# Decoder layer for a prompt and a sample group: the sample attention's scores, softmax and weighting put in another order among the projections

## The chip, the cores and the metric

The kernel runs on one core of a Trainium2 chip. The metric is device microseconds of one execution. A core has engines that run their own instruction streams and meet at semaphores: TensorE (PE in the rows, with its weight loads as PEld), VectorE (DVE), ScalarE (ACT), GpSimd (POOL) and SyncE (SP), which here issues nearly all transfers.

## The reference, cut to what matters

One layer is computed for a prompt of 1024 tokens and for a sample group of 8 sequences with 4 new tokens each. The part in question is the sample group's window attention: 16 query heads share 4 key/value heads, and each sequence looks at its 128 cached keys and its own 4 new ones.

```python
def _window_attention(q, k, v, q_pos, k_pos, sinks):
    s = jnp.einsum('...qhgd,...khd->...hgqk', q, k, preferred_element_type=jnp.float32) * (HEAD_DIM ** -0.5)
    ...
    m = jnp.maximum(jnp.max(s, axis=-1, keepdims=True), sink)
    p = jnp.exp(s - m)
    denom = jnp.sum(p, axis=-1, keepdims=True) + jnp.exp(sink - m)
    o = jnp.einsum('...hgqk,...khd->...qhgd', p / denom, v.astype(jnp.float32))
```

Around it stand the projection of the normalised tokens (`h @ w_in`), the conditioning `mod = silu(c) @ w_ada + b_ada`, whose parts scale later stages, the prompt's own attention in 128-blocks, a gated recurrence, and a mixture of experts.

## The kernel before

The program is written out by hand, one instruction stream for each engine, with semaphores between them. After the query, key and value projections of all 1056 tokens, TensorE goes through the following, in this order (from line 2246 on):

- `ada_piece(12)` and `(13)`: two pieces of a conditioning product. A piece is one 512 KB slab of `w_ada` (tile `wlate`) times the conditioning vectors. Sixteen pieces add up in PSUM bank 4.
- `first_out(0)`: a projection tile, 352 tokens of one 128-column block of the recurrence's input, in 24 matmuls (8 slices of the model dimension, three products of split operands each).
- `ada_piece(14)` and `(15)`, the last two.
- the scores of the 8 sample sequences, in three PSUM banks (3, 3 and 2 sequences): for each a mask matmul (`mask_s`) and four small ones (`kcx` by `qs`, one for each key/value head). One semaphore step, `s_pe` 1, stands behind all of them.
- `first_out(1)`.
- transposes of the probabilities, twice four sequences: `pS` (the 128 cached keys) and `pZ` (the 4 new ones); the second half of `pS` goes to bank 4, where the conditioning sum was.
- weighting by the values: 4 matmuls `pTn` by `vtok` (new tokens), then 32 matmuls `pTs` by `vc` (cached ones), one key/value head after the other, 8 sequences each. A head's result takes one half of the PSUM partitions: heads 0 and 2 the lower 64, heads 1 and 3 the upper.
- `first_out(2)`, and then round 0 of the prompt's attention (`pe_round(0, True)`): scores `kT` by `qst`, with the remaining conditioning products (`slab(s)`, tile `wslab`) between.

The softmax between scores and transposes is shared: VectorE takes the maxima of the three banks (`mxs`, L1581), makes the negative maxima and sink terms (`ngs`, `sks`), ScalarE does eight exponentials (L1124) and one for the sinks, VectorE adds, inverts, scales all of `pS` in one instruction (L1587) and copies the new tokens' part to `pZ` (L1589). Ahead of that VectorE's `keep_mod(0)` (L1546, L1547) adds bias and scale to the conditioning sum of bank 4, so it waits for piece 15. ScalarE copies the transposed probabilities out of PSUM (`pTs`, `pTn`) and issues the store of the shifted key cache (`kws`). SyncE's loads of the first four `wslab` halves (L630) are guarded by buffer reuse: the third waits for the scores and for the `kws` store, the fourth for the weighted sum. GpSimd stages `qst` for round 0 (L953, L961) once the sample's outputs are written.

Of the kernel before, what the change touches and what calls it, by code (L numbers as in the profile page):

```python
# [51 lines left out]
N_SLAB = 2 * KC  # L52
# [7 lines left out]
PIECES = KC // 2  # L60
# [118 lines left out]
def build(nc, I, O):  # L179
    ctx = ExitStack()  # L180
    with ctx:
# [95 lines left out]
        pS = at("pS", [P, NB, P + NT], tmp0 + 512)  # L277
        pZ = at("pZ", [P, NB * 36], tmp0 + 512 + 1056)
        pTs = at("pTs", [P, NB, P], tmp0 + 512 + 1056 + 288)
        pTn = at("pTn", [NS, NB, P], tmp0 + 512 + 1056 + 288 + 1024)  # L280
        ss0 = tmp0 + 512 + 1056 + 288 + 2048
# [9 lines left out]
        assert u0 + 3 * 1024 + 32 <= wv0  # L291
# [243 lines left out]
        def bc(ap, shape):  # L535
            return ap.broadcast_to(list(shape))
# [56 lines left out]
        def s_bank(q):  # L593

            return (3, 5, 6)[q]

        def number(i, o):

            return N_QK + 12 * i - 3 + o + (3 if isinstance(i, int) and i == 0 and o < 3 else 0)

        @block.sync
        def _(sp):
# [329 lines left out]
        def _(pool):  # L932
# [15 lines left out]
            pool.wait_ge(s_dve, 9)  # L948
            pool.wait_ge(st_kws, 32)
# [69 lines left out]
        def _(act):  # L1019
# [99 lines left out]
            act.wait_ge(ada_kept, PIECES + 1)  # L1119
            store_mod(0)  # L1120

            act.wait_ge(s_dve, 7)
            for b in range(NB):
                act.activation(pS[:, b, :], ps[:, s_bank(b // 3), (b % 3) * (P + NT):(b % 3 + 1) * (P + NT)], ACT.Exp,  # L1124
                               bias=ngs[:, b:b + 1], scale=SCALE, accum_out=sms[:, b:b + 1])
            act.activation(skes[:, :], sks[:, :], ACT.Exp).then_inc(s_act, 1)
            for hf in range(2):
                act.wait_ge(s_pe, 2 * hf + 2)
                act.activation(pTs[:, 4 * hf:4 * hf + 4, :], ps[:, (7, 4)[hf], :].rearrange("p (b r) -> p b r", b=4), ACT.Copy).then_inc(s_act, 1)
                act.wait_ge(s_pe, 2 * hf + 3)  # L1130
                act.activation(pTn[:, 4 * hf:4 * hf + 4, :], ps[0:NS, s_bank(hf), :].rearrange("p (b r) -> p b r", b=4), ACT.Copy).then_inc(s_act, 1)

            act.wait_ge(s_dve, 2)
            for p in range(2):
                act.dma_start(O["kws"][:, p], kcx[:, p, :, NT:P + NT]).then_inc(st_kws, 16)


            act.wait_ge(s_dve, 9)
# [325 lines left out]
        def _(dve):  # L1464
            c = Chain(dve, ch_dve)
            V = nc.vector
# [77 lines left out]
            def keep_mod(g):  # L1544

                c(V.tensor_tensor(modq[:, g, :], modq[:, g, :] if g else ps[:, 4, :], badaq[:, g, :], ALU.add))  # L1546
                V.scalar_tensor_tensor(modq[:, g, :], modq[:, g, :], addc[:, g:g + 1], gainq[:, g, :], ALU.add, ALU.mult).then_inc(ada_kept, 1)  # L1547
# [28 lines left out]
            dve.wait_ge(ada_done, PIECES + N_SLAB)  # L1576
            keep_mod(0)
            c(V.memset(pZ[:, :], 0.0))
            dve.wait_ge(s_pe, 1)
            for q, nb in enumerate((3, 3, 2)):  # L1580
                c(V.tensor_reduce(mxs[:, 3 * q:3 * q + nb], ps[:, s_bank(q), 0:nb * (P + NT)].rearrange("p (b k) -> p b k", b=nb), AX_X, ALU.max))  # L1581
            c(V.scalar_tensor_tensor(ngs[:, :], mxs[:, :], -SCALE, bc(nsink_s[:, :], (P, NB)), ALU.mult, ALU.min))
            V.tensor_tensor(sks[:, :], ngs[:, :], bc(nsink_s[:, :], (P, NB)), ALU.subtract).then_inc(s_dve, 1)
# [15 lines left out]
            dve.wait_ge(s_dve, 9)  # L1599
# [112 lines left out]
            keep_mod(1)  # L1712
# [394 lines left out]
        def _(pe):  # L2107
            def mm(out, lhsT, rhs, start, stop):
                return pe.matmul(out, lhsT, rhs, start=start, stop=stop, skip_group_check=True)  # L2109
# [131 lines left out]
            def first_out(o):  # L2241
                pe.wait_ge(proj_kept, number(0, o) - 2)
                pe.wait_ge(p_split, PAIR[0, 6])
                project(ps[:, o, 0:GW], wA_up[0], wA_low, o).then_inc(proj_done, 1)
# [3 lines left out]
            first_out(0)  # L2248
            ada_piece(14)
            ada_piece(15)  # L2250
# [24 lines left out]
            for kv in range(4):  # L2275
                p, a = kv // 2, HD * (kv % 2)
                for b in range(NB):
                    ins = mm(ps[a:a + HD, 6, P * p + 16 * b:P * p + 16 * b + 16], vc[:, b, HD * kv:HD * kv + HD],
                             pTs[:, b, 32 * kv:32 * kv + 16], False, True)
            ins.then_inc(s_pe, 1)  # L2280
            first_out(2)
# [18 lines left out]
            pe.wait_ge(s_dve, 9)  # L2300
# [488 lines left out]
```

## Time and profile before

| | us |
|---|---|
| median of 3 runs | 1685.8 |
| the three runs | 1685.08, 1685.8, 1690.02 |
| the profiled execution, its own time | 1685.88 |
| its span (first to last instruction) | 1684.0 |

The profile is of one execution. Times in its rows count from the first instruction of the span; 1.88 us of the execution lie outside the span. TensorE's "busy" is from the start of a matmul to its modelled end, so rows overlap, and the pace of a stream is read from the distance of its starts.

### The profile page before, as it was taken

What the parts mean: (1) busy time and instruction counts of PE and PEld (TensorE: products, weight loads), DVE (VectorE), ACT (ScalarE), POOL (GpSimd) and SP (SyncE); (2) the same over time, 40 slices, a digit from 0 to 9 for tenths busy, and PEclk for the clock granted to TensorE, in tenths of its full rate; (3) what the DMA queues carried; (4) which work ended last, traced back from release to release, by engine and by line L of the source; (5) the groups of instructions that cost most, each with busy time, mean ns of one, the idle gap of its engine ahead of it and who ended that gap; (6) DMA issues with size and microseconds to landing.
All of it is one profiled execution on the core that took longest, in us unless ns stands there. A gap on an engine that the chain in (4) does not pass through costs nothing. (4 is left out here: it accounts for less than half of the span.)

```text
span 1684.0 us, 27184 instructions
## 1 busy us (share of the span) xinstructions
PE 1601.7 (95%) x11089; PEld 1161.9 (69%) x11089; DVE 743.4 (44%) x1468; ACT 625.8 (37%) x1130; POOL 126.9 (8%) x218
## 2 busy tenths in 40 slices
PE   6999989999999989999999999988998999999997
PEld 2889877888888889999999989762333333333344
DVE  3523446888888773454555457670000000000006
ACT  4526435666666653343444354411110111111113
POOL 0000011111111000000000030000000000000012
PEclk9999999999999999999999999988999999999998
DMA  9464561111111286373457564879999999999988
GB/s 359 169 212 154 163 209 60 54 46 51 54 54 55 73 290 202 125 275 126 135 174 234 188 203 147 338 280 391 424 398 428 425 425 423 406 408 399 408 326 318
DMA packets 98866, 404.66 MB, mean 240 GB/s; under 512 B 13431, under 2 KB 42135, under 8 KB 85800
## 3 DMA queue, kind: packets, MB, share of 16 engines
q1 hardware_dynamic: 86736, 380.23, 59.6%
q0 software_dynamic: 6992, 17.78, 2.7%
q10 hardware_dynamic: 5016, 4.93, 1.0%
q8 instruction: 88, 1.44, 0.4%
q14 instruction: 34, 0.28, 0.1%
HBM read 364.83 MB, written 44.32 MB: 243 GB/s over the span
## 5 line engine op out<-in xcount | busy, mean ns | idle before, releaser
L1236 ACT ACTIVATE wup<-wraw 128x1024 fp32r<-128x1024 f32 x120 | 126.7, 1059 | 266.0 <-PE ps L2109 221.5
L1730 DVE TENSOR_TENSOR wlow<-wraw,wup 128x1024 fp32r<-128x1024 f32 x112 | 136.9, 1224 | 148.9 <-ACT wup L1236 148.3
L2109 PE MATMUL ps<-wg,xT 128*32 128x512 f32 (+2 forms) x1072 | 156.8, 612 | 11.4 <-DMA wg<-w_gate 10.6
L2109 PE MATMUL ps<-wd,aT 128*32 128x512 f32 (+2 forms) x1072 | 148.5, 593 | 6.8 <-DMA wd<-w_down 5.4
L2109 PE MATMUL ps<-wu,xT 128*32 128x512 f32 (+2 forms) x1072 | 150.3, 597 | 3.3 <-DMA wu<-w_up 3.3
L2109 PE MATMUL ps<-h_up,wup 128*128 128x384 f32 (+1 forms) x384 | 125.7, 327 | 3.5 <-DVE wlow L1730 3.5
L2109 PE MATMUL ps<-h_up,wlow 128*128 128x384 f32 (+1 forms) x384 | 124.5, 324 | 0.0
L2109 PE MATMUL ps<-h_low,wup 128*128 128x384 f32 (+1 forms) x384 | 124.5, 324 | 0.0
L2109 PEld LDWEIGHTS ps<-wd,aT 128*32 128x32 f32 (+2 forms) x1072 | 46.8, 117 | 105.1 <-issue 103.3
L2109 PEld LDWEIGHTS ps<-wg,xT 128*32 128x32 f32 (+2 forms) x1072 | 44.9, 119 | 105.7 <-issue 102.5
L1186 ACT ACTIVATE pp<-pp,ngm 128x257 f32<-128x257 f32 x128 | 64.3, 504 | 122.8 <-DVE ngm L1613 122.2
L2109 PEld LDWEIGHTS ps<-wu,xT 128*32 128x32 f32 (+2 forms) x1072 | 46.4, 117 | 91.8 <-issue 89.8
L2109 PE MATMUL ps<-hp_up,wA_up 128*128 128x352 f32 x312 | 108.5, 348 | 1.1 <-DVE hp_low L1490 1.1
L2109 PE MATMUL ps<-hp_up,wB_up 128*128 128x352 f32 x312 | 106.1, 340 | 1.6 <-ACT gB L1162 1.6
L2109 PE MATMUL ps<-hp_low,wA_up 128*128 128x352 f32 x312 | 102.0, 327 | 0.0
L2109 PE MATMUL ps<-hp_up,wA_low 128*128 128x352 f32 x312 | 101.9, 327 | 0.0
L2109 PE MATMUL ps<-hp_up,wB_low 128*128 128x352 f32 x312 | 100.7, 323 | 0.0
L2109 PE MATMUL ps<-hp_low,wB_up 128*128 128x352 f32 x312 | 100.6, 323 | 0.0
L1426 ACT ACTIVATE aT<-ps 128x512 f32<-128x512 f32 x20 | 11.9, 597 | 230.1 <-PE ps L2602 230.1
L2051 DVE TENSOR_TENSOR sgm<-sgm,ps 128x512 f32<-128x512 f32 x20 | 13.8, 688 | 167.7 <-ACT sgm L1418 167.7
L961 POOL COPY qst<-oT 64x128 f32<-64x128 f32 x128 | 57.1, 446 | 278.9 <-ACT oT L1215 274.5
L2109 PEld LDWEIGHTS ps<-h_up,wup 128*128 128x128 f32 x384 | 73.1, 190 | 4.7 <-issue 4.4
(416 smaller groups left out, 3243.6 us busy)
## 6 DMA issues: line engine op xcount, KB each, us to landing
wg<-w_gate SPq DMA_DIRECT2D x32, 2048.0 KB, 14.8
wu<-w_up SPq DMA_DIRECT2D x32, 2048.0 KB, 15.4
wd<-w_down SPq DMA_DIRECT2D x32, 2048.0 KB, 14.1
wraw<-w_ga SPq DMA_DIRECT2D x24, 512.0 KB, 3.5
wraw<-w_gr SPq DMA_DIRECT2D x24, 512.0 KB, 3.9
wraw<-w_at SPq DMA_DIRECT2D x24, 512.0 KB, 3.5
wraw<-w_lr SPq DMA_DIRECT2D x24, 512.0 KB, 3.5
wraw<-w_out SPq DMA_DIRECT2D x24, 512.0 KB, 3.7
```

The costliest lines, as they stand in the source:

```text
L961: pool.tensor_copy(qst[half, u % 4, a, :], oT[half, u, i * P:(i + 1) * P]).then_inc(u_staged, 1)
L1186: ins = act.activation(pp[:, s % 2, a, :], pp[:, s % 2, a, :], ACT.Exp, bias=ngm[:, s % 2, a:a + 1], scale=-1.0, accum_out=sme[:, s % 2, a ...
L1236: act.activation(wup[n % UP][:, :, :], wraw[n % RAW][:, :, :], ACT.Copy).then_inc(w_rounded, 1)
L1426: act.activation(aT[:, :, :], ps[:, 6, :].rearrange("p (m c) -> p m c", c=P), ACT.Copy).then_inc(a_kept, 1)
L1730: V.tensor_tensor(low_part(n)[:, :, :], wraw[n % RAW][:, :, :], wup[n % UP][:, :, :].bitcast(F32), ALU.subtract).then_inc(w_split, 1)
L2051: V.tensor_tensor(sgm[:, :], sgm[:, :], ps[:, 2, :], ALU.mult).then_inc(ch_moe, 1)
L2109: return pe.matmul(out, lhsT, rhs, start=start, stop=stop, skip_group_check=True)
```

## The change

It reorders the same work on all engines; six sums and two copies on VectorE become more and smaller instructions, and nothing else is added.

- TensorE: `first_out(0)` and `first_out(1)` both stand ahead of the scores, pieces 14 and 15 behind them. `first_out(2)` is cut in three: 2 of its 8 slices ahead of the transposes, 2 between transposes and weighting, 4 after the weighting.
- A semaphore step follows each bank of scores; VectorE takes maximum, `ngs` and `sks` bank by bank, and ScalarE waits bank by bank.
- VectorE scales `pS` and fills `pZ` in two halves of four sequences, and TensorE waits for each half apart. The bias sum of the conditioning stands between the halves (it empties bank 4), the scaling after the second; the store of the result on ScalarE moves behind the copies of the transposed probabilities.
- The weighting alternates between the two heads of a pair for each sequence instead of finishing one head first.
- SyncE issues the `kws` store, ahead of the first `wslab` loads. GpSimd waits only for the transposes before it clears `qst`; the temporaries are laid out so that this is free.

```diff
-            pool.wait_ge(s_dve, 9)
-            pool.wait_ge(st_kws, 32)
+            pool.wait_ge(s_pe, 7)
...
+            sp.wait_ge(s_dve, 2)
+            for p in range(2):
+                sp.dma_start(O["kws"][:, p], kcx[:, p, :, NT:P + NT]).then_inc(st_kws, 16)
             slab_half(16)
             slab_half(17)
-            sp.wait_ge(s_pe, 1)
+            sp.wait_ge(s_pe, 3)
             sp.wait_ge(st_kws, 32)
             slab_half(18)
-            sp.wait_ge(s_pe, 6)
+            sp.wait_ge(s_pe, 8)
             slab_half(19)
...
-            dve.wait_ge(ada_done, PIECES + N_SLAB)
-            keep_mod(0)
             c(V.memset(pZ[:, :], 0.0))
-            dve.wait_ge(s_pe, 1)
             for q, nb in enumerate((3, 3, 2)):
...
+                some = slice(3 * q, 3 * q + nb)
+                dve.wait_ge(s_pe, q + 1)
...
+            for hf in range(2):
+                half = slice(4 * hf, 4 * hf + 4)
+                c(V.tensor_tensor(pS[:, half, :], pS[:, half, :], bc(rcs[:, half].unsqueeze(2), (P, 4, P + NT)), ALU.mult))
+                V.tensor_copy(pZ[:, :].rearrange("p (b x) -> p b x", b=NB)[:, half, 0:NT], pS[:, half, P:]).then_inc(s_dve, 1)
+                if hf == 0:
+                    dve.wait_ge(ada_done, PIECES + N_SLAB)
+                    c(add_bias(0))
+            scale_mod(0)
+            dve.wait_ge(s_pe, 8)
...
             ada_piece(12)
             ada_piece(13)
-            first_out(0)
-            ada_piece(14)
-            ada_piece(15)
+            for o in range(2):
+                first_out(o).then_inc(proj_done, 1)
...
-            ins.then_inc(s_pe, 1)
-            first_out(1)
-            pe.wait_ge(s_dve, 8)
+                if b in (2, 5, 7):
+                    ins.then_inc(s_pe, 1)
+            ada_piece(14)
+            ada_piece(15)
+            first_out(2, range(0, 2))
             for hf in range(2):
+                pe.wait_ge(s_dve, 10 + hf)
...
+            first_out(2, range(2, 4))
             pe.wait_ge(s_act, 5)
...
-            for kv in range(4):
-                p, a = kv // 2, HD * (kv % 2)
+            for p in range(2):
                 for b in range(NB):
...
+                    for kv in (2 * p, 2 * p + 1):
+                        a = HD * (kv % 2)
...
             ins.then_inc(s_pe, 1)
-            first_out(2)
+            first_out(2, range(4, KC)).then_inc(proj_done, 1)
```

Place one is TensorE's stream around the last two conditioning pieces (`wlate`); `hp_up`, `hp_low` with `wA` are `first_out`. Before, the last matmul of `first_out(0)` is followed by the pieces and these by the scores:

```order
L2109 MATMUL ps<-hp_up,wA_low 128x352
L2109 MATMUL ps<-wlate_96,cE 32x512 x2
L2109 MATMUL ps<-wlate_97,cE 32x512 x2
L2109 MATMUL ps<-mask_s,identb 128x132
L2109 MATMUL ps<-kcx,qs 32x132 x4
```

In the changed kernel the end of the scores is followed by the pieces, these by six matmuls of `first_out(2)`, and then come the transposes:

```order
L2113 MATMUL ps<-kcx,qs 32x132 x4
L2113 MATMUL ps<-wlate_96,cE 32x512 x2
L2113 MATMUL ps<-wlate_97,cE 32x512 x2
L2113 MATMUL ps<-hp_up,wA_up_98 128x352
L2113 MATMUL ps<-hp_low,wA_up_98 128x352
L2113 MATMUL ps<-hp_up,wA_low 128x352
L2113 MATMUL ps<-hp_up,wA_up_98 128x352
L2113 MATMUL ps<-hp_low,wA_up_98 128x352
L2113 MATMUL ps<-hp_up,wA_low 128x352
L2272 MATMUL ps<-ident,pS 128x128 x4
```

The two pieces moved from ahead of the scores to behind them, and a quarter of a projection tile stands between them and the transposes.

Place two is TensorE's stream from the transposes to the weighting (`pTn`, `pTs`). Before:

```order
L2109 MATMUL ps<-hp_up,wA_low 128x352
L2265 MATMUL ps<-ident,pS 128x128 x4
L2269 MATMUL ps<-ident,pZ 32x128 x4
L2265 MATMUL ps<-ident,pS 128x128 x4
L2269 MATMUL ps<-ident,pZ 32x128 x4
L2109 MATMUL ps<-pTn,vtok 64x128 x4
L2109 MATMUL ps<-pTs,vc 64x16 x32
L2109 MATMUL ps<-hp_up,wA_up_98 128x352
```

And in the changed kernel:

```order
L2272 MATMUL ps<-ident,pS 128x128 x4
L2276 MATMUL ps<-ident,pZ 32x128 x4
L2272 MATMUL ps<-ident,pS 128x128 x4
L2276 MATMUL ps<-ident,pZ 32x128 x4
L2113 MATMUL ps<-hp_up,wA_up_98 128x352
L2113 MATMUL ps<-hp_low,wA_up_98 128x352
L2113 MATMUL ps<-hp_up,wA_low 128x352
L2113 MATMUL ps<-hp_up,wA_up_98 128x352
L2113 MATMUL ps<-hp_low,wA_up_98 128x352
L2113 MATMUL ps<-hp_up,wA_low 128x352
L2113 MATMUL ps<-pTn,vtok 64x128 x4
L2113 MATMUL ps<-pTs,vc 64x16 x32
```

Another quarter tile came between transposes and weighting; the 32 matmuls of `pTs` are the same ones, in alternating order of heads, which these rows don't show.

Place three is VectorE's softmax. Before, the conditioning sum (`modq`) comes first, then one step for all three banks and one scaling:

```order
L1546 TENSOR_TENSOR modq<-ps,badaq 128x512
L1547 SCALAR_TENSOR_TENSOR modq<-modq,addc,gainq 128x512
L1578 MEMSET pZ 128x288
L1581 TENSOR_REDUCE mxs<-ps 128x3 x2
L1581 TENSOR_REDUCE mxs<-ps 128x2
L1582 SCALAR_TENSOR_TENSOR ngs<-mxs,nsink_s 128x8
L1583 TENSOR_TENSOR sks<-ngs,nsink_s 128x8
L1585 TENSOR_TENSOR sms<-sms,skes 128x8
L1586 RECIPROCAL rcs<-sms 128x8
L1587 TENSOR_TENSOR pS<-pS,rcs 128x1056
L1589 COPY pZ<-pS 128x8x4
```

In the changed kernel, from the last of the three banks on:

```order
L1579 TENSOR_REDUCE mxs<-ps 128x2
L1580 SCALAR_TENSOR_TENSOR ngs<-mxs,nsink_s 128x2
L1581 TENSOR_TENSOR sks<-ngs,nsink_s 128x2
L1583 TENSOR_TENSOR sms<-sms,skes 128x8
L1584 RECIPROCAL rcs<-sms 128x8
L1587 TENSOR_TENSOR pS<-pS,rcs 128x528
L1588 COPY pZ<-pS 128x4x4
L1543 TENSOR_TENSOR modq<-ps,badaq 128x512
L1587 TENSOR_TENSOR pS<-pS,rcs 128x528
L1588 COPY pZ<-pS 128x4x4
L1546 SCALAR_TENSOR_TENSOR modq<-modq,addc,gainq 128x512
```

The conditioning's two instructions moved from ahead of the maxima to the place between the halves and behind them, and each half of the probabilities is ready on its own.

## Rows read from the trace of the kernel before

**Rows 1.** Page, busy time: microseconds (share of the span) and instructions of each engine.

```profile
PE 1601.7 (95%) x11089; PEld 1161.9 (69%) x11089; DVE 743.4 (44%) x1468; ACT 625.8 (37%) x1130; POOL 126.9 (8%) x218
```

**Rows 2.** Timeline of PE, 197 to 242 us: start, duration; in brackets idle time and releaser.

```profile
197.30 1.06 PE L2109 MATMUL ps<-wlate,cE 128*32 128x512 f32 x8
198.30 0.43 PE L2109 MATMUL ps<-hp_up,wA_up 128*128 128x352 f32 x1
...
205.67 1.05 PE L2109 MATMUL ps<-wlate,cE 128*32 128x512 f32 x4 [3.26 <-DMA wlate<-w_ada]
...
207.93 0.23 PE L2109 MATMUL ps<-mask_s,identb 128*128 128x132 bf16 x1
...
212.11 0.43 PE L2109 MATMUL ps<-hp_up,wA_up 128*128 128x352 f32 x1
...
215.90 0.32 PE L2109 MATMUL ps<-hp_up,wA_low 128*128 128x352 f32 x1
219.42 0.66 PE L2265 MATMUL ps<-ident,pS 128*128 128x128 f32 x4 [3.20 <-DVE pZ L1589]
...
220.35 0.60 PE L2265 MATMUL ps<-ident,pS 128*128 128x128 f32 x4
...
222.19 0.65 PE L2109 MATMUL ps<-pTn,vtok 32*64 32x128 f32 x8 [0.80 <-ACT pTn L1131]
222.78 4.37 PE L2109 MATMUL ps<-pTs,vc 128*64 128x16 f32 x64
227.07 0.66 PE L2109 MATMUL ps<-hp_up,wA_up 128*128 128x352 f32 x1
...
232.99 1.02 PE L2109 MATMUL ps<-kT,qst 128*128 128x256 f32 x4
...
236.54 1.10 PE L2109 MATMUL ps<-wslab,cE 128*32 128x64 f32 x64 [0.44 <-ACT xlp L1154]
```

**Rows 3.** Windows of all engines: length, busy (and instructions), granted clock, DMA share, GB/s.

```profile
226.00:227.00 1.00, 1.00 (x11) 1.00 (x10) 0.00 (x0) 0.00 (x0) 0.00 (x0) 0.50 0.11 28
231.00:232.00 1.00, 1.00 (x6) 1.00 (x6) 0.00 (x0) 0.00 (x0) 0.58 (x3) 0.79 1.12 299
260.00:275.00 15.00, 11.70 (x55) 8.13 (x52) 6.35 (x22) 6.93 (x19) 2.00 (x7) 0.77 0.14 41
```

**Rows 4.** Timeline of DVE, 204 to 228 us.

```profile
205.15 0.62 DVE L1575 COPY qs<-oT 128x128 f32<-128x128 f32 x4
208.04 0.69 DVE L1546 TENSOR_TENSOR modq<-ps,badaq 128x512 f32<-128x512 f32 x1 [2.27 <-PE ps L2109]
...
212.31 1.64 DVE L1581 TENSOR_REDUCE mxs<-ps 128x3 f32<-128x396 f32 x3 [2.49 <-PE ps L2109]
...
217.90 1.26 DVE L1587 TENSOR_TENSOR pS<-pS,rcs 128x1056 f32<-128x1056 f32 x1
219.19 0.18 DVE L1589 COPY pZ<-pS 128x32 f32<-128x32 f32 x1
```

**Rows 5.** Timeline of ACT, 209 to 222 us.

```profile
214.39 0.37 ACT L1124 ACTIVATE pS<-ps,ngs 128x132 f32<-128x132 f32 x1 [12.12 <-DVE sks L1583]
...
217.17 0.25 ACT L1126 ACTIVATE skes<-sks 128x8 f32<-128x8 f32 x1
...
220.61 0.57 ACT L1131 ACTIVATE pTn<-ps 32x512 f32<-32x512 f32 x1
```

**Rows 6.** Windows of tile `pTs`, PE alone: length, busy (records touched), clock, DMA.

```profile
223.00:223.25 0.25, 0.25 (x8) 1.00 1.01 307
223.50:223.75 0.25, 0.25 (x11) 1.00 0.93 229
222.78:224.60 1.82, 1.82 (x38) 1.00 0.99 290
```

**Rows 7.** DMA issues, 221 to 233 us: size of each, median us to landing.

```profile
wslab<-w_ada SPq DMA_DIRECT2D x2, 512.0 KB, 4.4
```

**Rows 8.** The same, 197 to 212 us.

```profile
hp_low_dram<-hp_low SPq DMA_DIRECT2D x1, 528.0 KB, 9.8
```

More of the change, by code:

```diff
@@ L276, in build @@
         qs = at("qs", [P, 2, NB, 32], tmp0)
[L277 to L281, printed above, removed]
+        pZ = at("pZ", [P, NB * 36], tmp0 + 512)
+        ss0 = tmp0 + 512 + 288
+        pS = at("pS", [P, NB, P + NT], tmp0 + 1056)
+        pTs = at("pTs", [P, NB, P], tmp0 + 1056 + 1056)
+        pTn = at("pTn", [NS, NB, P], tmp0 + 1056 + 1056 + 1024)
+        assert ss0 + 48 <= tmp0 + 1056 and tmp0 + 1056 + 1056 + 2048 <= wv0
         mxs, ngs, sks, sms, skes, rcs = [at(n, [P, NB], ss0 + 8 * i) for i, n in
@@ L290, in build @@
         pT = at("pT", [P, 2, 4, P], u0 + 1024 + 1024 + 32)
-        assert u0 + 3 * 1024 + 32 <= wv0
+        assert u0 + 3 * 1024 + 32 <= wv0 and u0 + 1024 <= tmp0 + 1056 + 1056
         l1 = ew0 + 2 * EW - 5 * TOK - 8
@@ L1117, in store_mod @@
                 act.dma_start(mod_dram[g].rearrange("j r n -> (j r) n"), modq[:, g, :]).then_inc(st_mod, 16)
-            act.wait_ge(ada_kept, PIECES + 1)
-            store_mod(0)
-            act.wait_ge(s_dve, 7)
             for b in range(NB):
+                if b % 3 == 0:
+                    act.wait_ge(s_dve, 7 + b // 3)
                 act.activation(pS[:, b, :], ps[:, s_bank(b // 3), (b % 3) * (P + NT):(b % 3 + 1) * (P + NT)], ACT.Exp,
@@ L1127, in _ @@
             for hf in range(2):
-                act.wait_ge(s_pe, 2 * hf + 2)
+                act.wait_ge(s_pe, 2 * hf + 4)
                 act.activation(pTs[:, 4 * hf:4 * hf + 4, :], ps[:, (7, 4)[hf], :].rearrange("p (b r) -> p b r", b=4), ACT.Copy).then_inc(s_act, 1)
-                act.wait_ge(s_pe, 2 * hf + 3)
+                act.wait_ge(s_pe, 2 * hf + 5)
                 act.activation(pTn[:, 4 * hf:4 * hf + 4, :], ps[0:NS, s_bank(hf), :].rearrange("p (b r) -> p b r", b=4), ACT.Copy).then_inc(s_act, 1)
[L1133 to L1138, printed above, removed]
+            act.wait_ge(ada_kept, PIECES + 1)
+            store_mod(0)
+            act.wait_ge(s_dve, 12)
             act.wait_ge(st_kws, 32)
@@ L1542, in _, with add_bias, scale_mod @@
             c(V.tensor_scalar(nsink_s[:, :], nsink_s[:, :], -1.0, None, ALU.mult))
-            def keep_mod(g):
-                c(V.tensor_tensor(modq[:, g, :], modq[:, g, :] if g else ps[:, 4, :], badaq[:, g, :], ALU.add))
+            def add_bias(g):
+                return V.tensor_tensor(modq[:, g, :], modq[:, g, :] if g else ps[:, 4, :], badaq[:, g, :], ALU.add)
+            def scale_mod(g):
                 V.scalar_tensor_tensor(modq[:, g, :], modq[:, g, :], addc[:, g:g + 1], gainq[:, g, :], ALU.add, ALU.mult).then_inc(ada_kept, 1)
@@ L1598, in _ @@
             dve.wait_ge(st_kws, 32)
-            dve.wait_ge(s_dve, 9)
+            dve.wait_ge(s_dve, 12)
             l(V.memset(xlp[:, 0:XPAD], 0.0))
@@ L1711, in _ @@
             dve.wait_ge(ada_kept, PIECES + KC + 1)
-            keep_mod(1)
+            c(add_bias(1))
+            scale_mod(1)
             for i in range(1, BLKS):
@@ L2239, in outs, with first_out @@
                         mm(out, wlg[:, o % 2, :], xc[:, GC[(o - 6) // 2]], True, True).then_inc(proj_done, 1)
[L2241 to L2244, printed above, removed]
+            def first_out(o, ks=range(KC)):
+                if 0 in ks:
+                    pe.wait_ge(proj_kept, number(0, o) - 2)
+                    pe.wait_ge(p_split, PAIR[0, 6])
+                return project(ps[:, o, 0:GW], wA_up[0], wA_low, o, ks)
             ada_piece(12)
             ada_piece(13)
-            first_out(0)
-            ada_piece(14)
-            ada_piece(15)
+            for o in range(2):
+                first_out(o).then_inc(proj_done, 1)
             pe.wait_ge(ld_small, 16 * N_SMALL)
@@ L2274, in _ @@
                 mm(ps[a:a + HD, 6, P * p:P * (p + 1)], vtok[0:NS, TILES, HD * kv:HD * kv + HD], pTn[:, :, 32 * kv:32 * kv + 16], p == 0, False)
-            for kv in range(4):
-                p, a = kv // 2, HD * (kv % 2)
+            for p in range(2):
                 for b in range(NB):
-                    ins = mm(ps[a:a + HD, 6, P * p + 16 * b:P * p + 16 * b + 16], vc[:, b, HD * kv:HD * kv + HD],
-                             pTs[:, b, 32 * kv:32 * kv + 16], False, True)
+                    for kv in (2 * p, 2 * p + 1):
+                        a = HD * (kv % 2)
+                        ins = mm(ps[a:a + HD, 6, P * p + 16 * b:P * p + 16 * b + 16], vc[:, b, HD * kv:HD * kv + HD],
+                                 pTs[:, b, 32 * kv:32 * kv + 16], False, True)
             ins.then_inc(s_pe, 1)
-            first_out(2)
+            first_out(2, range(4, KC)).then_inc(proj_done, 1)
             def slab(s):
@@ L2299, in _ @@
             pe.sem_inc(u_pv, 2)
-            pe.wait_ge(s_dve, 9)
+            pe.wait_ge(s_dve, 12)
             def pe_round(i, begin=False):
```

11 lines of the change are left out of this document (4 added, 7 removed).

## Prediction

> **What bounds the kernel now.** The page's busy times come first: TensorE is busy for 95% of the span and no other engine for half of it [rows 1]. So time is won where TensorE stands idle or runs slowly, and the first question is how much of that lies in the stretch that the change reorders. The timeline of TensorE gives it [rows 2]. From the start of `first_out(0)` (198.30) to round 0 (232.99) 34.7 us pass. Three idle times are in brackets: 3.26 us for the load of `wlate`, 3.20 us for `pZ`, 0.80 us for `pTn`. The fourth loss is in the pace. The 24 matmuls of `first_out(1)` start between 212.11 and 215.90, 0.165 us apart, so a tile costs 3.95 us; `first_out(2)`, the same 24, needs from 227.07 to 232.99, 5.92 us. The windows show why: the granted clock is full (2.4 GHz) to 224.60 [rows 6], 0.50 (1.2 GHz) at 226, and back at about 231.4, since the window 231 to 232 has 0.79 [rows 3]. What TensorE did before the fall: nothing from 216.2 to 219.4, then transposes, a wait, and the weighting with 16-column matmuls. The weighting, 64 records in about 4.3 us, suffers too: 38 records touch its first 1.82 us, 0.048 us each, at which 64 would take 3.1 us. So the low clock costs 2.0 us in `first_out(2)` and 1.2 in the weighting. Together 10.5 us of the 34.7 are not work at full clock.
>
> After round 0 starts, every transfer and engine in the program is released by work of that round or later, so a shift of its start should reach the end. The sum is therefore the new start of round 0 against 232.99, taken off the profiled execution's 1685.88 us, which is within 0.1 of the median 1685.8.
>
> **The change, step by step.** Times are on the old time axis; nothing changes ahead of 198.30.
>
> *Two tiles first.* Two tiles back to back end at 198.30 + 2 x 3.95 = 206.2. The scores' operands are ready at 205.15 + 0.62 = 205.8 [rows 4], so the scores start at S = 206.2 instead of 207.93, and the `wlate` load, which had landed before 207.9, is covered: its 3.26 us of idle time hold a tile now. If that load came later by the `kws` store, which now starts at about 205, 4 us of scores are still ahead of the pieces.
>
> *Scores and pieces.* Scores take 212.11 - 207.93 = 4.18 us (to 210.4), two pieces 198.30 - 197.30 = 1.0 (to 211.4), six matmuls 1.0. TensorE is free for the transposes at 212.4.
>
> *Softmax.* Before, `pZ` was there 219.42 - 207.93 = 11.5 us after the scores began [rows 2]. Now by bank: the scores of a bank reach VectorE at S + 1.8, 3.3 and 4.4 (the last was 212.31 - 207.93, the others by 3/8 and 6/8 of 4.18 and the same 0.2). A maximum costs 1.64 x 3/8 = 0.61 us, or 0.41 for two sequences; the two small operations take 214.39 - 213.95 = 0.44 [rows 4, 5], three times now instead of once, but twice under scores that still run. The eight exponentials took 217.17 - 214.39 = 2.78, 0.35 each [rows 5]. Bank 1 ends at S + 1.8 + 1.05 + 1.04 = 3.9, bank 2 at 3.34 + 1.05 + 1.04 = 5.4, bank 3 (ready at 5.2, behind ScalarE) at 6.1. From the sinks' exponential to the scaling are 217.90 - 217.17 = 0.73, to S + 6.85; half of the scaling and copy is at most 0.65 + 0.23. The first half is ready at S + 7.7 = 213.9. TensorE waits from 212.4, 1.5 us instead of 3.2.
>
> *Second half.* The bias sum stands ahead of it (0.7 us, [rows 4]), so it follows 0.7 + 0.9 = 1.6 later, at 215.5, while four-sequence transposes need 0.93 (219.42 to 220.35): a second wait of about 0.7. ScalarE's copies end 220.61 + 0.57 - 219.42 = 1.76 after a half's transposes begin, at 217.3. Meanwhile TensorE has transposes to 216.4 and six matmuls to 217.4: the old 0.80 us wait is covered. Weighting starts at 217.4.
>
> *Weighting.* `pTn` 0.59 (to 218.0). For `pTs` the trace of before does not show the new order as such, but it has places like it. Inside one head, 8 records touch a window of 0.25 us; where one head goes over into the next, which writes the other half of the partitions, 11 do [rows 6]. A record lasts 0.21 us, so in the first (0.25 + 0.21)/8 gives a pace of 0.058, and 3.6 records were under way at the window's start; then 7.4 started in the other, a pace of 0.034. Bounds: 0.058 (no gain, 3.7 us for 64) and 0.017 (four column groups in the `slab` matmuls, 64 in 1.10, [rows 2]; 1.1 us). I take 0.034, the nearest row of the same matmuls: 2.2 us, to 220.2. By the Trainium skill, TensorEngine Tiling (Array Packing), Key Properties, different tiles can load weights and multiply in parallel; the crossing window agrees.
>
> *The rest.* Twelve matmuls, 2.0 us, at full clock to 222.2. Changing between whole-array and part-array matmuls costs about 0.2 us each time (the score batches pay it, inside 4.18); there is one more change than before, within the rounding. GpSimd's staging starts at about 216.5 instead of 227.9 and is out of the way. The `kws` store and the four loads lie under this work (rival 3 takes the fourth). ScalarE's store of the conditioning and VectorE's second scaling run while TensorE weights.
>
> Round 0 starts at 222.2 instead of 232.99: 10.8 us less, **1675.1 us**. Against the losses above: 3.3 of load, 1.0 of the softmax's 3.2 (1.5 and 0.7 stay), 0.8 for `pTn`, 3.2 of clock, 0.9 of the weighting at full clock, and 1.3 because the two pieces ran apart (205.67 to 207.93) and now follow each other in 1.0: 10.5, the rest is rounding.
>
> **The rivals.**
>
> 1. *The weighting stays at 0.058 and the clock falls in it.* Then `pTs` takes 3.7 us (+1.5), and as little happens on TensorE as before its fall. At the low level 4.35 us did 2.4 us of work, so about 20 of the 64 records at double pace (+1.0), twelve matmuls (+1.6) and the first 2 us of round 0 (+0.9): 10.8 - 5.0 = 5.8 won, 1680.1. For it: heads 0 and 1 share all 128 rows. Against: the crossing window. By the Trainium skill, TensorE: Matmul & The Clock Gate, Part 3, a weight load overlaps running matmuls only where the row group differs, which would forbid the faster pace here; the trace's 11 records against 8 disagree. Chance 0.15.
>
> 2. *Faster weighting, but the clock still falls* about when it ends: twelve matmuls and the first of round 0, +2.5: 1677.6. For it: from 212.4 to 220.2 TensorE has only 1.0 us of dense work; before, the fall came 8.4 us after dense work ended at 216.2. Against: that 1.0 us stands in the middle, and dense work resumes 4 us sooner. Chance 0.22.
>
> 3. *Round 0 waits for its fourth load.* It is issued only after the weighting (220.2), and `slab(1)` needs it about 0.5 us into the group that began 3.55 us after round 0 did (236.54 - 232.99), so at 226.3, 6.1 us later. Such a load took 4.4 us [rows 7]: hidden. In the crowded queue of 200 us a transfer took 9.8 [rows 8]: then 3.7 us come back, 1678.8. Chance 0.10.
>
> 4. *Slower: the clock stays low through round 0.* Dense work behind the weighting shrinks from 24 matmuls to 12, and round 0's mixture has to bring the clock back. Scores (1.02) and `slab` (1.10) of one step [rows 2] would take 2.1 us more at half speed. Five of the eight steps at the low level eat the whole gain; all eight, with the twelve matmuls (+1.6), give 1675.1 + 1.6 + 17 = 1693.7. Against: at about 262 the clock fell and came back in the thin work between rounds 0 and 1 (mean 0.77 over 15 us, so about 7 us low, [rows 3]). Chance 0.04.
>
> **How the numbers follow.** My forecast (10.8 won, give or take 1.5) has 0.44; the remaining 0.05 is a gain that drains into something later that I have not seen, to no change. A measurement of this kernel tells 0.3%, 5 us, from no change: the limit is 1680.7. Faster takes the forecast, rivals 2 and 3, and two thirds of rival 1: 0.86, of which I take 0.03 off for the neighbourhood of the limit. Slower is rival 4, same the rest. Low end: the pace of 0.017 (-1.1) and a fall at 262 that costs 2 us less: 1672. High end: rival 1, with half a microsecond: 1680.6.
>
> **What would show it.** The idle time ahead of `wlate` is gone and the scores start at about 206.2. `pZ` ends two waits of TensorE, 1.5 and 0.7 us. 64 records of `pTs` take about 2.2 us at full clock. The clock is full to the end of `first_out(2)`. Round 0 starts at about 222, and from there rows repeat 10 to 11 us earlier to the end. Wrong would make it: a low window between 216 and 228, a wait on `wslab` in `slab(1)`, or a later stage that takes back the shift.

## The result, and the profile after

The changed kernel takes 1671.38 us (median of 4, 1669.68 to 1674.48) against 1687.76 us before (median of 4): ratio 0.9898, interval 0.9875 to 0.9922. That is 16.4 us quicker. The forecast was 10.7 us (1675.1), with 1672.0 us as the low end, and the result lies 0.6 us under that. The direction and the place were right; 5.7 us more came than the sum held.

The profiled execution took 1672.81 us. The page of the changed kernel shows about the same work for TensorE as [rows 1], 8.5 us less of it busy, and six more instructions on VectorE:

```profile
span 1671.0 us, 27190 instructions
PE 1593.2 (95%) x11089; PEld 1154.4 (69%) x11089; DVE 744.5 (45%) x1474; ACT 626.4 (37%) x1130; POOL 126.8 (8%) x218
```

The timeline of TensorE in the changed kernel answers to [rows 2] (start, duration, and in brackets the idle time and what ended it):

```profile
198.61 1.06 PE L2113 MATMUL ps<-wlate,cE 128*32 128x512 f32 x8
...
207.40 0.23 PE L2113 MATMUL ps<-mask_s,identb 128*128 128x132 bf16 x1
...
215.08 0.66 PE L2272 MATMUL ps<-ident,pS 128*128 128x128 f32 x4 [1.28 <-DVE pZ L1588]
...
216.63 0.66 PE L2272 MATMUL ps<-ident,pS 128*128 128x128 f32 x4 [0.45 <-DVE pZ L1588]
...
218.62 0.65 PE L2113 MATMUL ps<-pTn,vtok 32*64 32x128 f32 x8
219.20 2.04 PE L2113 MATMUL ps<-pTs,vc 128*64 128x16 f32 x64
...
223.20 1.03 PE L2113 MATMUL ps<-kT,qst 128*128 128x256 f32 x4
...
230.69 0.65 PE L2113 MATMUL ps<-wslab,cE 128*32 128x64 f32 x32 [1.37 <-DMA wslab<-w_ada]
231.85 0.65 PE L2113 MATMUL ps<-wslab,cE 128*32 128x64 f32 x32 [0.50 <-DMA wslab<-w_ada]
```

From the start of pieces 12 and 13 (the first row) to round 0 (the `kT,qst` row) I call it the stretch. It now takes 24.59 us; before it took 232.99 - 197.30 = 35.69 [rows 2]. So 11.1 us are won there. The idle time for `wlate` is gone, the 3.20 us for `pZ` became 1.28 and 0.45, nothing waits for `pTn`, and the 64 records of `pTs` take 2.04 us instead of 4.37. The last two rows show a wait in round 0: `slab(2)` stands 1.87 us for its load.

VectorE's timeline answers to [rows 4]: maxima bank by bank while TensorE still makes scores, the first half of the probabilities ready at 215.0, the second at 216.6.

```profile
209.17 0.57 DVE L1579 TENSOR_REDUCE mxs<-ps 128x3 f32<-128x396 f32 x1 [1.79 <-PE ps L2113]
...
214.85 0.17 DVE L1588 COPY pZ<-pS 128x16 f32<-128x16 f32 x1
...
216.40 0.17 DVE L1588 COPY pZ<-pS 128x16 f32<-128x16 f32 x1
```

The DMA issues of the changed kernel from 219 to 233 us (size of each, median us to landing) show a full queue: more loads share it there than in [rows 7], and one takes 5.7 us instead of 4.4.

```profile
wslab<-w_ada SPq DMA_DIRECT2D x7, 512.0 KB, 5.7
```

But the window of [rows 7] ends where round 0 begins. At the same place around round 0, from 228.8 to 242.8 us, the kernel before shows nearly the same:

```profile
wslab<-w_ada SPq DMA_DIRECT2D x6, 512.0 KB, 5.6
```

So the full queue alone does not explain a longer wait in `slab(2)`.

The windows of the changed kernel (the stretch, then round 0; the columns of [rows 3]) give the granted clock: full through the stretch, 0.96 in round 0.

```profile
198.61:223.20 24.59, 22.85 (x249) 17.78 (x249) 11.36 (x30) 10.06 (x26) 3.25 (x9) 1.00 0.75 242
223.20:261.83 38.63, 32.29 (x654) 22.89 (x653) 25.64 (x84) 18.92 (x63) 5.98 (x16) 0.96 0.57 190
```

In the kernel before, the same two have 0.90 and 0.91:

```profile
197.30:232.99 35.69, 28.21 (x250) 22.28 (x249) 10.58 (x24) 9.86 (x26) 3.25 (x9) 0.90 0.59 178
...
232.99:271.67 38.68, 33.44 (x653) 23.53 (x653) 25.63 (x84) 18.81 (x63) 5.96 (x16) 0.91 0.52 179
```

Round 0 costs the same in both: the clock is up for longer and `slab(2)` waits longer, and this pair does not take the two apart. So the stretch accounts for 11.1 us. These two executions differ by 13.1 us as a whole (1685.88 and 1672.81), and the timed medians by 16.4, which is 5.3 us more than the stretch gave. That is what the experiments look for.

### The profile page after: what moved, and what is told of

It is laid out like the page before. It is cut to its first block and busy times, and to the rows that moved or that the text cites. A ratio compares the mean times of both kernels' runs of the same rounds, so it can differ in the third digit from the quotient of the medians.

```text
span 1671.0 us, 27190 instructions
## 1 busy us (share of the span) xinstructions
PE 1593.2 (95%) x11089; PEld 1154.4 (69%) x11089; DVE 744.5 (45%) x1474; ACT 626.4 (37%) x1130; POOL 126.8 (8%) x218
## 5 line engine op out<-in xcount | busy, mean ns | idle before, releaser
L2113 PE MATMUL ps<-wg,xT 128*32 128x512 f32 (+2 forms) x1072 | 158.8, 621 | 11.1 <-DMA wg<-w_gate 10.3
```

## The experiments

**Theory 1:** the whole effect lies in the stretch, and what is left over is TensorE's clock, which falls at different places from one execution to the next. **Theory 2 (rival):** later stages become quicker as a rule too. A second question goes with them: which parts of the change carry the stretch.

### The changed kernel again, unaltered (a1_again)

> The changed kernel once more, unaltered, against the kernel before. Theory 1 (stretch): the gain is that of the stretch from the first projection tile to round 0, 11.1 us in the two traces, less about 1 us of later loads in slab(2), and whatever the medians show beyond that is chance of later clock falls: 9 to 13 us over many rounds. Theory 2 (later too): the change also makes later stages quicker by 4 to 6 us, so 15 to 18 us again.

Measured: 1673.25 us (median of 6), before 1686.16 (median of 20), ratio 0.9925 (0.991 to 0.994): 12.9 us by the medians, 12.7 by the ratio. The windows of this execution, stretch and round 0:

```profile
196.74:221.33 24.59, 22.86 (x250) 17.78 (x249) 11.35 (x30) 10.06 (x26) 3.25 (x9) 1.00 0.76 241
221.33:257.98 36.65, 30.77 (x654) 21.93 (x653) 25.73 (x84) 18.81 (x63) 6.10 (x16) 1.00 0.59 201
```

The stretch repeats to 0.01 us. Round 0 is 2 us shorter: here the clock does not fall in it (1.00 against 0.96), and `slab(2)` waits 1.08 us for its load instead of 1.87.

### The stretch padded back to its old length (a2_pad)

66 matmuls more behind the weighting, into a bank that is free; nothing uses their result.

```diff
             ins.then_inc(s_pe, 1)
+            for n in range(66):
+                mm(ps[:, 7, 0:GW], wA_up[0][:, n % KC, :], hp_up[:, n % KC, GC[2]], True, True)
             first_out(2, range(4, KC)).then_inc(proj_done, 1)
```

> The changed kernel with 66 more dense matmuls (into a spare bank, their result unused) after the weighting: 66 x 0.16 = 10.6 us, as much as the stretch won. Theory 1: round 0 starts about 0.5 us earlier than in the kernel before and the loads for slab(2) are in time, so the gain against before is 0 to 3 us. Theory 2: what lies beyond the stretch stays, 4 to 7 us against before.

Measured: 1681.56 us (median of 12), ratio 0.9987 (0.9973 to 1.0002). The window of the padded kernel's stretch:

```profile
194.67:231.45 36.78, 35.04 (x316) 29.63 (x315) 11.36 (x30) 10.19 (x26) 3.26 (x9) 0.95 0.55 173
```

The stretch is 36.78: 24.59 and 10.6 of padding are 35.2, and a fall of the clock (0.95 over 36.78 is 3.7 us at 1.2 GHz) accounts for the rest. The fall does not lie in the padding. It lies over the second half of the transposes and the quarter tile behind them, ahead of the weighting, where this kernel has the same instructions and the same two waits (1.28 and 0.45 us) as the changed one:

```profile
212.69 1.09 PE L2272 MATMUL ps<-ident,pS 128*128 128x128 f32 x4 [0.45 <-DVE pZ L1588]
```

```profile
212.69:216.28 3.59, 3.59 (x15) 2.98 (x15) 0.60 (x1) 1.39 (x3) 1.25 (x2) 0.52 0.68 269
```

So the new order does not rule a fall out. The times decide little between the theories. By the ratio 2.2 us of the gain are left (-0.3 to 4.6), which is theory 1's range; by the medians 4.6, which is theory 2's. The twelve times form two groups (seven from 1679.66 to 1681.6, five from 1685.44 to 1689.26), and the profiled execution is one of the first. Theory 1 also expected the loads for `slab(2)` in time, and they were not: it waits 1.41 and 0.56 us here, so the earlier start of round 0 is not what makes this wait. Theory 2 is taken up again behind the last runs.

### The weighting head by head again (a3_by_head)

```diff
-            for p in range(2):
+            for kv in range(4):
+                p, a = kv // 2, HD * (kv % 2)
                 for b in range(NB):
-                    for kv in (2 * p, 2 * p + 1):
-                        a = HD * (kv % 2)
```

> The changed kernel with only the weighting's order put back (one head after the other). If the alternation is worth what the trace shows, pTs takes 3.1 to 3.7 us instead of 2.04 at full clock: 1.1 to 1.7 us slower than the changed kernel. Rival: the longer thin stretch also brings a clock fall back there, then 3.5 to 5.5 us slower. Rival: the order doesn't matter, same time.

Measured: 1675.94 us (median of 6), ratio 0.9935 (0.992 to 0.995). The timeline of TensorE:

```profile
216.61 3.29 PE L2113 MATMUL ps<-pTs,vc 128*64 128x16 f32 x64
...
221.85 1.03 PE L2113 MATMUL ps<-kT,qst 128*128 128x256 f32 x4
```

At full clock the 64 records take 3.29 us against 2.04. The stretch is 221.85 - 196.02 = 25.83, 1.24 longer. The alternating order is worth 1.2 us, and the clock stays up without it: rival 1's fall did not come in this trace.

### The kernel before with the alternating weighting alone (a4_before_alternating)

The edit of a3 the other way round, in the kernel before.

> The kernel before with only the weighting's order changed (heads of a pair alternate). If alternation alone quickens it, 64 records take 2.0 to 2.2 us instead of 4.37, and dense work resumes 2.2 us sooner. With the clock fall kept at its place: 2 to 3 us gained. If the shorter weighting also averts the fall: 4 to 4.5 us. Rival: no gain, since the weighting is bound by something other than the weight loads of one column half.

Measured: 1683.58 us (median of 9, 1677.06 to 1684.55), ratio 0.9969 (0.9954 to 0.9984). The windows and the timeline of its stretch, each in one row:

```profile
199.35:235.06 35.71, 28.53 (x249) 20.70 (x249) 10.58 (x24) 10.20 (x26) 1.62 (x4) 0.86 0.49 152
```

```profile
227.17 2.14 PE L2109 MATMUL ps<-pTs,vc 128*64 128x16 f32 x64
```

The weighting itself is as quick as in the changed kernel, but the clock still falls (0.86, about 10 us at 1.2 GHz). In this trace the falls lie on the pieces, the transposes and the last tile. The stretch is no shorter than the 35.69 of the first trace of before, though 2.0 us shorter than the mean of three traces of before (37.72; the other two follow below). The gain is 5.2 us by the ratio (2.7 to 7.8) and 2.6 by the medians. The quicker weighting alone buys a part of the gain, and in this trace it does not hold the clock.

### The pieces ahead of the scores, tile 1 behind them (b1_pieces_back)

```diff
-            for o in range(2):
-                first_out(o).then_inc(proj_done, 1)
+            first_out(0).then_inc(proj_done, 1)
+            ada_piece(14)
+            ada_piece(15)
...
-            ada_piece(14)
-            ada_piece(15)
+            first_out(1).then_inc(proj_done, 1)
             first_out(2, range(0, 2))
```

> The changed kernel with the two conditioning pieces put back ahead of the scores and the second projection tile behind the scores. My prediction's sum: the 3.3 us wait for the load comes back, but the tile then fills the softmax's wait, so the stretch from pieces 12 and 13 to round 0 grows by 2.8 us, from 24.6 to 27.4. Rival: the waits add up, so the whole 3.3 us and the pieces' second 1.3 come back and the softmax's wait stays, 29 us or more.

Measured: 1674.19 us (median of 4; before 1687.28), ratio 0.9933 (0.9913 to 0.9952). Its timeline:

```profile
203.12 1.05 PE L2113 MATMUL ps<-wlate,cE 128*32 128x512 f32 x4 [1.57 <-DMA wlate<-w_ada]
204.86 1.05 PE L2113 MATMUL ps<-wlate,cE 128*32 128x512 f32 x4 [0.68 <-DMA wlate<-w_ada]
```

The stretch is 25.86 us, 1.3 longer and not 2.8. The tile behind the scores covers the softmax, as expected: both `pZ` waits (1.73) are gone. The load came sooner than reckoned: the two waits are 2.25 us together, where the first trace of before has 3.48 (3.26 [rows 2] and 0.22 for the second piece), which is 1.2 of the 1.5 us. Loads and softmax share one cover: a tile hides one of them or the other, and here the choice matters by 1.3 us.

### The softmax in one step, one scaling (b2_softmax_whole)

```diff
+            dve.wait_ge(s_pe, 3)
             for q, nb in enumerate((3, 3, 2)):
...
-                dve.wait_ge(s_pe, q + 1)
...
-            for hf in range(2):
-                half = slice(4 * hf, 4 * hf + 4)
...
+            c(V.tensor_tensor(pS[:, :, :], pS[:, :, :], bc(rcs[:, :].unsqueeze(2), (P, NB, P + NT)), ALU.mult))
```

> The changed kernel with the softmax put back to one step for all banks and one scaling; the bias sum follows it. The first half is ready 11.4 us after the scores begin instead of 7.7, the second with it: the stretch grows by 3.3 us (3.8 less the second half's wait of 0.45), to 27.9. Rival: TensorE's longer wait (5 us, then transposes) also brings a clock fall into the weighting, as in the kernel before: 2 to 3 us more, 30 to 31. Rival: the halves are worth nothing since the copies out of PSUM set the pace, 25 to 26.

Measured: 1681.45 us (median of 10), ratio 0.996 (0.9942 to 0.9977). Its timeline and its window from 213 to 226 us:

```profile
216.54 1.12 PE L2272 MATMUL ps<-ident,pS 128*128 128x128 f32 x4 [5.21 <-DVEq L1588]
...
226.61 1.03 PE L2113 MATMUL ps<-kT,qst 128*128 128x256 f32 x4
```

```profile
213.00:226.00 13.00, 9.46 (x103) 8.37 (x104) 3.80 (x9) 3.85 (x13) 3.26 (x9) 0.74 0.30 107
```

One wait of 5.21 us stands in place of 1.28 and 0.45: 3.5 us more. The stretch is 226.61 - 196.14 = 30.47, 5.9 more. The other 2.4 us is the clock, which falls in the wait (0.74 over 13 us: 6.8 us low), so transposes start at 1.12 us instead of 0.66. This is the first rival's case.

### The third tile uncut, behind the weighting (b3_tile_uncut)

```diff
-            first_out(2, range(0, 2))
...
-            first_out(2, range(2, 4))
...
-            first_out(2, range(4, KC)).then_inc(proj_done, 1)
+            first_out(2).then_inc(proj_done, 1)
```

> The changed kernel with the third projection tile uncut behind the weighting. The two quarter tiles no longer fill waits: 1.0 us comes back ahead of the first transposes and 0.8 ahead of the weighting, so the stretch is 26.4 us at full clock. Rival: the thin stretch without dense work gets as long as in the kernel before, the clock falls in it, and the uncut tile and part of the weighting run at the low level, 28 to 30 us.

Measured: 1677.62 us (median of 7), ratio 0.9956 (0.9943 to 0.9969). Its timeline and the window of its stretch:

```profile
212.18 0.66 PE L2271 MATMUL ps<-ident,pS 128*128 128x128 f32 x4 [2.43 <-DVE pZ L1588]
...
213.72 1.12 PE L2271 MATMUL ps<-ident,pS 128*128 128x128 f32 x4 [0.45 <-DVE pZ L1588]
...
216.37 1.12 PE L2113 MATMUL ps<-pTn,vtok 32*64 32x128 f32 x8 [0.68 <-ACT pTn L1132]
217.42 3.60 PE L2113 MATMUL ps<-pTs,vc 128*64 128x16 f32 x64
```

```profile
195.71:226.05 30.34, 26.78 (x249) 21.36 (x249) 11.36 (x30) 10.20 (x26) 3.26 (x9) 0.83 0.64 210
```

By its waits the cut is worth (2.43 - 1.28) + 0.68 = 1.8 us. The stretch is 5.8 us longer. The other 4 us is a fall of the clock for 10 us (0.83 over 30.34), over the second half of the transposes, the weighting (3.60 instead of 2.04) and part of the tile. This is the rival's case. In one trace, then, the clock falls for longer without the two quarters of a tile. Whether the dense matmuls held it up or the shorter wait ahead of the transposes (1.28 instead of 2.43) is not taken apart here, and a2 shows a short fall with both quarters in place.

### More filled in: tile cut 4, 2, 2, earlier bias sum, loads ahead of the stores (b4_more_filled)

```diff
             slab_half(19)
+            for n in range(20, 22):
+                slab_half(n)
             sp.wait_ge(s_dve, 12)
...
+            dve.wait_ge(ada_done, PIECES + N_SLAB)
+            c(add_bias(0))
             dve.wait_ge(s_act, 1)
...
-            first_out(2, range(0, 2))
+            first_out(2, range(0, 4))
...
-            first_out(2, range(2, 4))
+            first_out(2, range(4, 6))
...
-            first_out(2, range(4, KC)).then_inc(proj_done, 1)
+            first_out(2, range(6, KC)).then_inc(proj_done, 1)
```

> The changed kernel taken further: four slices of the third tile ahead of the transposes, two between, two behind; the bias sum ahead of the softmax's sums instead of between the halves; the sample outputs' store and the load of the next weights behind the first two loads of round 0. By the changed kernel's trace: 1.0 of the 1.28 us wait filled, the 0.45 us wait gone, and 1.1 us of the 1.87 us wait for slab loads in round 0: 2.5 us quicker than the changed kernel, stretch 23.1. Rival: the waits only move, to the copies of the transposed probabilities or to the next loads, and the time is the changed kernel's within 1 us.

Measured: 1672.17 us (median of 6), ratio 0.9921 (0.9902 to 0.994). Its timeline:

```profile
214.17 0.66 PE L2273 MATMUL ps<-ident,pS 128*128 128x128 f32 x4 [0.39 <-DVE pZ L1592]
...
220.65 1.02 PE L2114 MATMUL ps<-kT,qst 128*128 128x256 f32 x4
...
232.13 0.65 PE L2114 MATMUL ps<-wslab,cE 128*32 128x64 f32 x32 [0.74 <-DMA wslab<-w_ada]
233.32 0.65 PE L2114 MATMUL ps<-wslab,cE 128*32 128x64 f32 x32 [0.53 <-DMA wslab<-w_ada]
```

The stretch is 23.03 us (220.65 - 197.62), 1.6 shorter, as worked out. The waits for `pZ` fall to 0.39. The wait of `slab(2)` for its load (1.87) is gone, but 1.27 us of the same kind appear one step later, in `slab(3)`: the wait moved. As a time it can't be told from the changed kernel (0.9925 and 0.9917 in the repeats), which is the rival's case for round 0.

### The kernel before against itself, and two more traces (c1, c2, c3)

No edit: the kernel before twice, the changed kernel once.

> The kernel before, unaltered, against itself: what the comparison finds where nothing differs, and a second trace of it. Same time within its interval. Theory 1 (what the medians gain beyond the stretch's 11.1 us is clock falls at other places in other executions): stretch 35.7 us give or take what falls in it, somewhere between 34 and 38. Theory 2 (later stages are slower in it by rule): stretch 35.7 and the later stages as in its first trace.

> The kernel before, a third trace. The theories as for the second.

> The changed kernel, unaltered, a third trace and more times: 11 to 14 us less than before. Theory 1: stretch 24.6 us with no clock fall in it a third time. Theory 2: the later stages together 2 to 4 us shorter than in the traces of the kernel before, with the same time at the low clock.

Measured: c1 1689.68 us (median of 12) against 1688.18 (median of 23), ratio 0.9997 (0.9979 to 1.0014), so two sets of one kernel differ by 1.5 us in their medians; c2, a single execution, 1686.31; c3 1673.81 (median of 6), ratio 0.9917 (0.9895 to 0.9939). The windows of stretch and round 0, first of c1, then of c2, then the stretch of c3:

```profile
195.06:233.91 38.85, 32.07 (x249) 25.43 (x249) 10.59 (x24) 10.19 (x26) 3.25 (x9) 0.78 0.51 164
233.91:275.82 41.91, 34.78 (x654) 24.46 (x653) 25.65 (x84) 19.14 (x63) 5.97 (x16) 0.88 0.49 165
```

```profile
196.80:235.43 38.63, 31.18 (x250) 23.50 (x249) 10.59 (x24) 10.20 (x26) 3.26 (x9) 0.82 0.52 165
235.43:274.70 39.27, 32.98 (x654) 23.57 (x654) 25.64 (x84) 18.88 (x63) 5.99 (x16) 0.91 0.51 176
```

```profile
195.73:220.33 24.60, 22.86 (x250) 17.79 (x250) 11.36 (x30) 10.06 (x26) 3.25 (x9) 1.00 0.75 240
```

This is most of the answer. The kernel before has the same stretch in three executions with 0.90, 0.78 and 0.82 of the full clock. Time at 1.2 GHz is twice the missing share times the length: about 7, 17 and 14 us. The stretch takes 35.69, 38.85 and 38.63 us. The changed kernel has 24.59, 24.59 and 24.60, at 1.00 in all three. The one profile that I had was the mildest of the three. In c1 the low clock begins in the wait for `pZ` and lasts to within 2 us of round 0 (the second fence is the window of that low stretch):

```profile
202.83 1.05 PE L2109 MATMUL ps<-wlate,cE 128*32 128x512 f32 x4 [2.67 <-DMA wlate<-w_ada]
...
216.59 1.12 PE L2265 MATMUL ps<-ident,pS 128*128 128x128 f32 x4 [3.21 <-DVE pZ L1589]
...
222.00 5.81 PE L2109 MATMUL ps<-pTs,vc 128*64 128x16 f32 x64
```

```profile
215.60:232.60 17.00, 15.33 (x105) 14.04 (x106) 1.45 (x5) 2.37 (x4) 3.25 (x9) 0.50 0.46 132
```

The transposes start with 1.12 us instead of the 0.66 of [rows 2], and the weighting takes 5.81 instead of 4.37. In c2 the clock falls at another place first, in the pieces behind the wait for `wlate`, whose second half takes 1.63 us instead of 1.05.

These traces also answer theory 2. From the start of round 1 to the end of the span the kernel before takes 1412.4, 1413.4 and 1409.8 us, and the changed one 1409.1, 1409.9 and 1409.7. The kernels of a4 and c4, whose later stages are those of the kernel before, take 1408.8 and 1410.1. So the later stages are not quicker as a rule.

### The kernel before with only its third tile cut (c4_before_cut_tile)

```diff
-            first_out(1)
+            first_out(1).then_inc(proj_done, 1)
+            first_out(2, range(0, 2))
             pe.wait_ge(s_dve, 8)
...
+            first_out(2, range(2, 4))
             pe.wait_ge(s_act, 5)
...
-            first_out(2)
+            first_out(2, range(4, KC)).then_inc(proj_done, 1)
```

> The kernel before with only the third projection tile cut as in the change (2 slices ahead of the transposes, 2 between transposes and weighting, 4 behind). By waits alone 1.0 + 0.8 us are filled: stretch 33.9. If dense work in the thin stretch also keeps the clock up, the fall's 3.2 us go too: 30.7. Rival: the fall only moves, 33 to 35.

Measured: 1683.22 us (median of 12), ratio 0.9969 (0.9953 to 0.9984). Its timeline, and the windows of its stretch and of two parts of it:

```profile
203.96 3.19 PE L2109 MATMUL ps<-wlate,cE 128*32 128x512 f32 x8 [3.17 <-DMA wlate<-w_ada]
207.08 0.29 PE L2109 MATMUL ps<-mask_s,identb 128*128 128x132 bf16 x1
...
220.94 0.66 PE L2267 MATMUL ps<-ident,pS 128*128 128x128 f32 x4 [0.82 <-DVE pZ L1589]
...
224.38 3.72 PE L2109 MATMUL ps<-pTs,vc 128*64 128x16 f32 x64
```

```profile
195.68:231.72 36.04, 32.05 (x250) 23.25 (x250) 10.59 (x24) 9.86 (x26) 2.43 (x7) 0.75 0.51 158
...
220.94:227.00 6.06, 6.06 (x86) 5.58 (x86) 0.00 (x0) 2.03 (x4) 0.00 (x0) 1.00 0.50 147
227.00:233.80 6.80, 6.80 (x40) 5.93 (x42) 0.69 (x5) 0.00 (x0) 3.26 (x9) 0.50 0.72 209
```

The gain is 5.2 us by the ratio (2.7 to 7.9). The stretch of the profiled execution, 36.04, is longer than all that was expected for it. The wait for `pZ` falls from 3.20 to 0.82 us, but the clock is no better (0.75, 18 us low). Here it falls in the other wait, that for `wlate`, and from the pieces to the scores 207.08 - 203.96 = 3.12 us pass, where in [rows 2] it is 207.93 - 205.67 = 2.26. It falls again in the weighting (3.72 us), with TensorE busy without a gap for 6 us and one quarter tile between transposes and weighting. So the cut alone does not hold the clock in the kernel before. The changed kernel, where no wait of the stretch is over 1.3 us, kept it in three traces of its own and lost it for 3.4 us in that of a2. One trace of c4 is all there is, and the falls of this kernel vary.

## Why the prediction was off, point by point

**Right: the sum of the waits and of the work.** The changed trace's first row stands 1.31 us later than that of [rows 2] (198.61 and 197.30). With this taken off, each forecast start has its measured one: scores 206.2, measured 206.1; first half of the transposes 213.9, measured 213.8; second 215.5, measured 215.3; weighting 217.4, measured 217.3; round 0 222.2, measured 221.9. The waits were 1.28 and 0.45 (forecast 1.5 and 0.7), and `pTn` was covered. The stretch gave 11.1 us, forecast 10.8.

**Right: the pace of the weighting.** 64 records took 2.04 us, 0.032 each; I took 0.034 from the crossing window, and 0.058 was the bound. Head by head it was 3.29 at full clock (0.051 each), between my two readings of it, 0.048 and 0.058. By the Trainium skill, TensorE: Matmul & The Clock Gate, Part 3, a weight load overlaps running matmuls only where the row group differs; all 64 use all 128 rows, and the two rates disagree with that rule. By the Trainium skill, TensorEngine Tiling (Array Packing), Key Properties, different tiles can load and multiply in parallel; the two rates agree with that.

**Right, with a thin margin: the clock stays up in the stretch.** It was 1.00 in all three traces of the changed kernel; rivals 1, 2 and 4 did not come. But it fell for 3.4 us in a2 in the same instructions, which cost 1.6 us, and for longer in b2 and b3, with one wait of 5.21 us, or without the two quarters of a tile.

**Partly: rival 3.** A wait for a load came, but as 1.87 us in `slab(2)`, not as 3.7 in `slab(1)`. In the profile of before the same `slab(2)` waits for its load too, 0.54 us:

```profile
240.66 0.65 PE L2109 MATMUL ps<-wslab,cE 128*32 128x64 f32 x32 [0.54 <-DMA wslab<-w_ada]
```

In this pair 1.3 us more are waited there. The wait differs between executions as the clock does: `slab(2)` waits 0.54, 2.47 and 0.75 us in the three traces of before, and 1.87, 1.08 and 2.03 in those of the changed kernel. So the mean gives 0.4 us back. The cause of the wait stays open, since the padded kernel has it as well (1.97).

**Wrong: the size of one term, the low clock in the kernel before.** The step was "the low clock costs 2.0 us in `first_out(2)` and 1.2 in the weighting". Those 3.2 us are about right for the execution that I read, and that was the mildest of three. In c1 the stretch is 3.2 us longer than in it, in c2 2.9, though c1's `wlate` wait is 0.6 shorter. The term is then 3.2 us in one execution and about 7 and 6 in the other two (an estimate from these lengths and waits), and what the change removes from the stretch is 11.1, 14.3 and 14.0 us, 13.1 in the mean. The repeats gained 12.9 us (a1) and 14.4 us (c3, 1688.18 - 1673.81), which lie in that span. The mechanism was in the sum; its size came from a single execution, while the median sees all of them. So the term was about 2 us too small for the mean of the three.

**Wrong: the low end.** It reached 1672.0 by the pace of the weighting and by a milder fall at 262 us. It held no bound for how the same kernel's clock differs between executions. Unaltered, the kernel before ran from 1681.72 to 1696.63 us in the timed runs here. The sum also took all that lies outside the stretch from one execution, and that part differs too: from round 1 to the end the profiled execution of the changed kernel was 3.2 us shorter than the one I read, by no rule (theory 2). What is left of the miss may be the chance of four runs a side: the 16.4 us of the first comparison is the largest of three: 16.4, 12.9 and 14.4. In the repeats the changed kernel took 1673.25 and 1673.81 us, both above my low end.

**What is left over.** Averaged over the three executions of each kernel that were profiled, 1687.97 and 1671.48, the difference is 16.5 us. Of it 13.1 lie in the stretch (37.72 against 24.59) and 1.8 in round 0 (39.95 against 38.11; the clock is low in it for longer before). The last 1.6 us are 2.3 from round 1 on, less 0.6 ahead of the stretch; a4 and c4 speak against a rule in the 2.3. The timed runs bear the parts out: by the ratios to the kernel before, a3 is 1.7 us slower than a1, b1 1.4, b2 5.9 and b3 5.2, each give or take some 3 us, and their traced stretches are 1.2, 1.3, 5.9 and 5.8 us longer. Whether round 0's 1.8 us are by rule stays open: its six values overlap (38.68, 41.91, 39.27 before; 38.63, 36.65, 39.04 changed).

## What to carry to other kernels

Three executions of one kernel agreed on a wait (3.20, 3.21 and 3.21 us for `pZ`) and not on the loss of clock in the same stretch (3.2 to about 7 us), so read a clock term from several executions, or carry a bound of twice what one profile shows. When a reordering removes the idle time ahead of thin work, count two gains, the wait and the clock behind it. And before a wait that is seen in one trace is called the price of a change, look for it in a second trace of the kernel before: here it was 0.54 us in one and 2.47 in another.

## What the runs showed of the hardware that I had not expected

- In the same stretch of the same kernel the granted clock was 0.90, 0.78 and 0.82, with the same instructions and waits of 2.9 to 3.6 us for the load and 3.2 us for the softmax; with waits of 1.28 and 0.45 us and dense matmuls between the thin ones it was 1.00 in three of three, and in a fourth with the same instructions (a2) it fell for 3.4 us.
- The clock fell in work without any gap as well: in c4 TensorE was busy for 6.06 us without one, with a granted clock of 1.00, and then it was 0.50 from 227.0 us on, in the middle of 64 back-to-back matmuls of 16 columns.
- In b3 the clock fell at a wait of 0.45 us, 1.1 us behind one of 2.43, and stayed down through such a row of 64. Without two quarters of a tile, 12 matmuls of 352 columns, the stretch was 5.8 us longer, where the waits explain 1.8.
- Matmuls of 16 columns that use all 128 rows and alternate between the column halves run at 0.032 us each, within one half at 0.051 us (2.04 and 3.29 us for 64).
